# Narrow norm statistics, sample columns on their own, conditioning among the first tiles, and a later head norm in a fused conformer step

**Trace summary.** The page is one execution under the profiler, slowest core; times in us unless marked ns, Lnnn a source line. Parts: engine busy times, 40 slices in busy tenths (PEclk is TensorE's granted clock), DMA queues, the critical chain, the costliest instruction groups (busy, mean ns, idle before and its releaser), DMA issues.

```text
span 3041.4 us, 42533 instructions
## 1 busy us (share of the span) xinstructions
PE 2906.8 (96%) x17487; PEld 2820.1 (93%) x17487; DVE 1512.5 (50%) x2513; ACT 631.9 (21%) x824; POOL 153.2 (5%) x259
## 2 busy tenths in 40 slices
PE   5899999999987999999999999999899999999995
PEld 4799999999987998998998998999799999999995
DVE  6133333333357865854954945753443333333336
ACT  3111111111123122222222133331121111111112
POOL 0000000000000703003003000000000000000000
PEclk8999999999998999999999999999999999999998
DMA  6312122111112122212212214223101111111111
GB/s 236 138 70 69 69 69 74 70 69 69 69 43 78 58 54 66 96 47 80 82 47 82 87 65 140 86 94 123 42 29 48 41 48 41 41 48 41 41 48 59
DMA packets 83119, 217.39 MB, mean 71 GB/s; under 512 B 28352, under 2 KB 28480, under 8 KB 82496
## 3 DMA queue, kind: packets, MB, share of 16 engines
q1 hardware_dynamic: 83000, 215.86, 20.7%
q10 hardware_dynamic: 8, 0.00, 0.0%
HBM read 184.03 MB, written 31.81 MB: 71 GB/s over the span
## 4 chain that ended last, share of the span: by engine, by line
PE 91%; DVE 5%; DVEq 2%; issue 1%; ACT 0%; DMA 0%; SPq 0%; ACTq 0%
PE slots L676 84%; PE bank_x L928 1%; DVE work L1352 1%; DVE work L1361 1%; PE bank_x L769 1%; PE bank_x L902 1%; DVEq L1376 1%; PE slots L789 1%; DVE w_lo L1314 1%; PE bank_x L892 0%; PE bank_y L905 0%; DVEq L1405 0%; PE bank_y L882 0%; PE bank_y L780 0%; PE bank_y L929 0%
## 5 line engine op out<-in xcount | busy, mean ns | idle before, releaser
L676 PE MATMUL slots<-u_hi,w_hi 128*128 128x364 f32 (+1 forms) x4032 | 919.0, 336 | 25.6 <-DVE u_lo L1385 14.1
L676 PE MATMUL slots<-u_lo,w_hi 128*128 128x364 f32 (+1 forms) x4032 | 893.9, 330 | 0.0
L676 PE MATMUL slots<-u_hi,w_lo 128*128 128x364 f32 (+1 forms) x4032 | 891.2, 330 | 0.0
L676 PEld LDWEIGHTS slots<-u_hi,w_hi 128*128 128x128 f32 x4032 | 696.4, 190 | 56.8 <-issue 49.8
L676 PEld LDWEIGHTS slots<-u_hi,w_lo 128*128 128x128 f32 x4032 | 704.2, 189 | 0.0
L676 PEld LDWEIGHTS slots<-u_lo,w_hi 128*128 128x128 f32 x4032 | 703.0, 189 | 0.0
L1314 DVE TENSOR_TENSOR w_lo<-w_raw,w_hi 128x1024 fp32r<-128x1024 f32 x220 | 269.6, 1226 | 445.5 <-ACT w_hi L1020 445.1
L1020 ACT ACTIVATE w_hi<-w_raw 128x1024 fp32r<-128x1024 f32 x220 | 232.0, 1055 | 756.5 <-PE slots L676 746.2
L1319 DVE SCALAR_TENSOR_TENSOR y<-glu,w_dw,y 128x1024 f32<-128x1024 f32 x240 | 302.2, 1300 | 10.4 <-issue 0.9
L1319 DVE SCALAR_TENSOR_TENSOR x<-slots,m_g,x 128x728 f32<-128x728 f32 x368 | 257.7, 742 | 0.2 <-issue 0.2
L1417 DVE TENSOR_TENSOR work<-work,slots 128x1092 f32<-128x1092 f32 x44 | 56.9, 1292 | 399.9 <-PE slots L676 399.6
(11 more groups left out here) (253 smaller groups left out, 1740.9 us busy)
## 6 DMA issues: line engine op xcount, KB each, us to landing
w_raw<-w_units_dram SPq DMA_DIRECT2D x220, 512.0 KB, 3.5
ada<-ada_units_dram SPq DMA_DIRECT2D x64, 512.0 KB, 6.1
st<-state_dram SPq DMA_DIRECT2D x32, 257.0 KB, 4.7
C_s_out<-st SPq DMA_DIRECT2D x32, 257.0 KB, 5.3
x_keep<-x SPq DMA_DIRECT2D x1, 4368.0 KB, 12.7
ga_keep<-th SPq DMA_DIRECT2D x8, 546.0 KB, 5.9
gb_keep<-th SPq DMA_DIRECT2D x8, 546.0 KB, 6.5
th<-gb_keep SPq DMA_DIRECT2D x8, 546.0 KB, 4.8
```

What stands on the lines that cost most here:

```text
L676: last = pe.matmul(slots[:, s, g, 0:b - a], w_of(w), r[:, k, a:b], start=(k == 0 and q == 0), stop=(k == K - 1 and q == 2))
```

**Old kernel.**

| | before |
|---|---|
| median of three runs | 3043.61 us (3040.87 to 3044.27) |
| profiled execution, its own time | 3043.16 us |
| its span | 3041.4 us |
| TensorE busy | 2906.8 us (96%) |
| VectorE busy | 1512.5 us (50%) |
| ScalarE busy | 631.9 us (21%) |
| GpSimd busy | 153.2 us (5%) |
| last ending chain: TensorE, VectorE, its issue | 91%, 5%, 2% |
| mean granted TensorE clock | 0.98 |

**Reference program.**

```python
def _rmsnorm(x, g):
    xf = x.astype(jnp.float32)
    y = xf * lax.rsqrt(jnp.mean(xf * xf, axis=-1, keepdims=True) + EPS)
    return (y * g.astype(jnp.float32)).astype(x.dtype)
...
    mod = jax.nn.silu(c) @ w_ada + b_ada
    sh1, sc1, g1, sh2, sc2, g2, sh3, sc3, g3 = [t[:, None, :] for t in jnp.split(mod, N_MOD, axis=-1)]
    h = _rmsnorm(x, norm_ffn1) * (1 + sc1) + sh1
    x = x + 0.5 * g1 * _swiglu(h, w1_gate, w1_up, w1_down)
    u = _rmsnorm(x, norm_mix) * (1 + sc2) + sh2
    p = u @ w_in + b_in
...
    hm = _headnorm(hm, mh_norm).reshape(Bn, T, D_MLSTM).astype(x.dtype)
...
    x = x + g2 * (z @ w_out)
    h = _rmsnorm(x, norm_ffn2) * (1 + sc3) + sh3
    x = x + 0.5 * g3 * _swiglu(h, w2_gate, w2_up, w2_down)
...
    y_prompt = _rmsnorm(yp, final_norm)
    y_sample = _rmsnorm(ys, final_norm)
```

**Modification.**

- The squares of tile 0 go straight to the sum; VectorE adds those of tiles 1 to 5; those of tiles 6 and 7 are added by the mean matmul, which accumulates over three sources. It writes only 32 partitions for each of the three column groups, so that root and reciprocal work on 96 x 364 elements instead of 128 x 1,088. A second matmul, from one partition of each group, spreads the reciprocal root to all partitions.
- Norms 1 and 2 (before the mixer and before the second feed-forward part) scale the sample columns of all eight tiles together; the first tile's prompt columns and the last norm read the spread values from PSUM.
- Ahead of the first projection two of the four early conditioning rounds are left, and the matmul of the third; the rest lies between its tiles.
- The gate weights are loaded and split before the last down projection of the first feed-forward part.
- In the mixer the head norm that serves chunk 5 and the samples comes after the state updates of samples 6 and 7.

```diff
+STATS = 96
+ADDED = KT - 3
...
+            sp.wait_ge(wg_cleared, 1)
+            sp.dma_start(wg_raw[:, :, 0:4], t_in["w_if"][:, :, 0:4]).then_inc(gate_w_in, 16)
+            sp.dma_start(wg_raw[:, :, 32:36], t_in["w_if"][:, :, 4:8]).then_inc(gate_w_in, 16)
             with repeat(sp, FG - 1, (unit, 6), (batch, 1)):
...
+            def norm_statistics(p):
+
+                s = open_slot()
+                pe.wait_ge(sq_added, (p + 1) * ADDED)
+                for n, src in enumerate((ss, sq[0], sq[1])):
+                    if n:
+                        pe.wait_ge(sq_done, p * KT + KT - 2 + n)
+                    for g in range(3):
+                        last = pe.matmul(slots[32 * g:32 * g + 32, s, 0, 0:GW], mean[:, 0:32], src[:, g * GW:(g + 1) * GW],
+                                         start=(n == 0), stop=(n == 2))
+                last.then_inc(part_done, 1)
+                jobs.take_part()
+                s = open_slot()
+                pe.wait_ge(root_ready, p + 1)
+                for g in range(3):
+                    last = pe.matmul(slots[:, s, g, 0:GW], mean[32 * g:32 * g + 1, :], root_d[32 * g:32 * g + 1, :], start=True, stop=True)
+                last.then_inc(part_done, 1)
+                jobs.take_part()
+
             def ffn(p, ada_too):
-                at = {(1, 5): (modulate,), (2, 1): (fold_up,), (2, 2): (modulate,), (2, 6): (fold_up,), (2, 7): (modulate,),
+                at = {(1, 0): (fold_up,), (1, 1): (modulate,), (1, 2): (fold_up,), (1, 5): (modulate,), (2, 1): (fold_up,), (2, 2): (modulate,), (2, 6): (fold_up,), (2, 7): (modulate,),
                       (3, 3): (fold_up,), (3, 4): (modulate,), (3, 7): (fold_up,)} if ada_too else {}
...
-            reduce_features(ss, sq_added, KT)
+            norm_statistics(0)
             pe.wait_ge(cs_ready, 1)
             pe.wait_ge(fold_ready, 1)
-            for n in range(EARLY_ADA):
+            for n in range(2):
                 modulate()
                 fold_up()
+            modulate()
             ffn(0, True)
...
-                    if sqs.n >= 2:
-                        act.wait_ge(sq_added, sqs(-1))
-                    act.activation(sq[k % 2][:, 0:NT], x[:, k, 0:NT], ACT.Square).then_inc(sq_done, 1)
-                    sqs.add()
+                    if k > 2:
+                        act.wait_ge(sq_added, ADDED * p + k - 2)
+                    act.activation(sq[k % 2] if k else ss, x[:, k, :], ACT.Square).then_inc(sq_done, 1)
...
+            def norm_root():
+
+                s, done, _ = jobs.take_part()
+                act.wait_ge(part_done, done)
+                act.activation(root_d, slots[0:STATS, s, 0, 0:GW], ACT.Sqrt, bias=eps_d[0:STATS, 0:1], scale=1.0 / D ** 2).then_inc(slot_free[s], 1)
+
+            def norm_copy(p):
+
+                s, done, _ = jobs.take_part()
+                act.wait_ge(part_done, done)
+                if p:
+                    act.wait_ge(s_scaled, p)
+                act.activation(tile3(rstd), bank3(s), ACT.Copy).then_inc(slot_free[s], 1)
...
                 if after_squares:
                     after_squares()
-                root(rstd)
+                norm_root()
+                if p == 0:
+                    norm_copy(p)
...
+                    if p and k == 0:
+                        norm_copy(p)
+                        act.wait_ge(s_ready, p)
+                        act.activation(u_hi[:, :, NP:NT], smp.rearrange("p (k n) -> p k n", k=KT), ACT.Copy).then_inc(s_hi_done, 1)
...
+            def sum_tile(p, k):
+
+                if 1 <= k <= ADDED:
+                    dve.drain()
+                    dve.wait_ge(sq_done, KT * p + k + 1)
+                    dve.tensor_tensor(ss[:, 0:NT], ss[:, 0:NT], sq[k % 2][:, 0:NT], ALU.add).then_inc(sq_added, 1)
+
+            def reciprocal_of_root():
+
                 s, _, freed = jobs.take_part()
                 dve.drain()
                 dve.wait_ge(slot_free[s], freed)
-                dve.reciprocal(rstd[:, 0:NT], rstd[:, 0:NT])
-                dve.drain()
+                dve.reciprocal(root_d, root_d).then_inc(root_ready, 1)
+                s, done, freed = jobs.take_part()
+                dve.wait_ge(part_done, done)
+                return s, freed
...
+            def norm(p):
+
+                sh = mods[:, 3 * p * KT:(3 * p + 1) * KT, :]
+                all_k = smp.rearrange("p (k n) -> p k n", k=KT)
+                all_b = smp.rearrange("p (k b t) -> p k b t", k=KT, b=NB)
+                x_b = x[:, :, NP:NT].rearrange("p k (b t) -> p k b t", b=NB)
+                per = lambda ap: ap.unsqueeze(3).to_broadcast([P, KT, NB, TB])
+                dve.drain()
+                dve.tensor_tensor(all_b, x_b, per(m_a[:, p, :, 1:NV]), ALU.mult)
+                s, freed = reciprocal_of_root()
+
+                t = tn[0]
+                pair = lambda ap: ap[:, 0:2 * GW].rearrange("p (g n) -> p g n", g=2)
+                stt(pair(t), pair(x[:, 0, :]), m_a[:, p, 0, 0:1], slots[:, s, 0:2, 0:GW], ALU.mult, ALU.mult)
+                stt(t[:, 2 * GW:NP], x[:, 0, 2 * GW:NP], m_a[:, p, 0, 0:1], slots[:, s, 2, 0:LP], ALU.mult, ALU.mult).then_inc(t_ready, 1)
+                dve.tensor_tensor(all_k, all_k, slots[:, s, 2, LP:LP + NB * TB].unsqueeze(1).to_broadcast([P, KT, NB * TB]),
+                                  ALU.mult).then_inc(s_scaled, 1)
+                dve.drain()
+                dve.tensor_tensor(all_b, all_b, per(sh[:, :, 1:NV]), ALU.add).then_inc(s_ready, 1)
+
+                def scaled(k):
+                    dve.drain()
+                    stt(tn[k % 2][:, 0:NP], x[:, k, 0:NP], m_a[:, p, k, 0:1], rstd[:, 0:NP], ALU.mult, ALU.mult).then_inc(t_ready, 1)
+
+                def low(k):
+                    dve.wait_ge(hi_ready, p * KT + k + 1)
+                    return stt(u_lo[:, k, 0:NP], tn[k % 2][:, 0:NP], sh[:, k, 0:1], u_hi[:, k, 0:NP].bitcast(F32), ALU.add, ALU.subtract)
+
+                low(0)
+                dve.wait_ge(s_hi_done, p)
+                dve.tensor_tensor(u_lo[:, :, NP:NT], all_k, u_hi[:, :, NP:NT].bitcast(F32), ALU.subtract).then_inc(h_ready, 1)
+                dve.wait_ge(slot_free[s], freed)
+                scaled(1)
+                for k in range(2, KT):
+                    scaled(k)
+                    low(k - 1).then_inc(h_ready, 1)
+                low(KT - 1).then_inc(h_ready, 1)
+                dve.drain()
...
-                    normalise("ps" if i == 5 else "p")
+                    if i != 5:
+                        normalise("p")
                 elif stage == 2:
...
                     if i == 4:
                         sums.add()
+                    if i == 7:
+                        normalise("ps")
...
-            sum_tile(KT - 1)
-            reciprocal_of_root()
+            s, _ = reciprocal_of_root()
...
-                stt(work[:, 4 + k % 4, 0:NT], x[:, k, 0:NT], vecs[:, NORMF, k:k + 1], rstd[:, 0:NT],
-                    ALU.mult, ALU.mult).then_inc(out_ready, 1)
+                out, g = work[:, 4 + k % 4, :], vecs[:, NORMF, k:k + 1]
+                pair = lambda ap: ap[:, 0:2 * GW].rearrange("p (g n) -> p g n", g=2)
+                stt(pair(out), pair(x[:, k, :]), g, slots[:, s, 0:2, 0:GW], ALU.mult, ALU.mult)
+                stt(out[:, 2 * GW:NT], x[:, k, 2 * GW:NT], g, slots[:, s, 2, 0:NT - 2 * GW], ALU.mult, ALU.mult).then_inc(out_ready, 1)
```

More of the change, by code:

```diff
@@ L65 @@
 JOBS_FFN = 2 * FT + 8 * FG
-JOBS_BEFORE_MIXER = 1 + JOBS_FFN + 1 + 1
-JOBS_BEFORE_TAIL = 1 + JOBS_FFN + 1 + 1 + 8 * KT
+JOBS_BEFORE_MIXER = 2 + JOBS_FFN + 2 + 1
+JOBS_BEFORE_TAIL = JOBS_BEFORE_MIXER + 8 * KT
 MEANS_AFTER = (1, 4)
@@ L166, in trunk @@
         sg, prod, ss, rstd = (work[:, i] for i in (0, 1, 2, 3))
+        smp = work[:, 1, 0:KT * NB * TB]
+        root_d = work[0:STATS, 0, 0:GW]
         sq = [work[:, 4], work[:, 5]]
@@ L224, in trunk @@
         eps = own("eps", [P, 1])
+        eps_d = own("eps_d", [P, 1])
         one = own("one", [P, 1])
@@ L234, in trunk @@
         ada_bufs = [ada, ada_next]
-        wg_hi = place("wg_hi", [P, KT, 36], F32R, r_z)
-        wg_lo = place("wg_lo", [P, KT, 36], F32R, r_z + KT * 36 * 4)
-        wg_raw = place("wg_raw", [P, KT, 36], F32, r_z + 2 * KT * 36 * 4)
+        r_wg = r_z + 4 * TILE + 4096
+        wg_hi = place("wg_hi", [P, KT, 36], F32R, r_wg)
+        wg_lo = place("wg_lo", [P, KT, 36], F32R, r_wg + KT * 36 * 4)
+        wg_raw = place("wg_raw", [P, KT, 36], F32, r_wg + 2 * KT * 36 * 4)
         rows = place("rows", [P, KT, W], F32, r_y)
@@ L270, in trunk @@
         x_final = sem("x_final")
+        root_ready, s_scaled, s_ready, s_hi_done = (sem(n) for n in ("root_ready", "s_scaled", "s_ready", "s_hi_done"))
         hid_hi_done, hid_ready = sem("hid_hi_done"), sem("hid_ready")
@@ L446, in _ @@
             load_unit()
-            sp.wait_ge(wg_cleared, 1)
-            sp.dma_start(wg_raw[:, :, 0:4], t_in["w_if"][:, :, 0:4]).then_inc(gate_w_in, 16)
```

(72 more changed lines are left out.)

**Predicted.** TensorE was taken to stand still behind a serial chain through four engines at the norms. Gains of 19.5 us at three norms, 3 at the start and 3 in the mixer summed to 25.5: 3018 us, range 3010 to 3027.

**After the run.** New time over old: 0.989, so faster.

The kernel after takes 3009.65 us (median of 4 runs, 3008.75 to 3011.33) against 3043.09 us: ratio 0.989, 95% interval 0.9879 to 0.9902. The profiled execution has a span of 3007.3 us, 34.1 us less than before.

The account below looks back on a forecast made before the run.

Parts of the forecast that it names:

- the start: Before the first projections: they begin some 9 us earlier, conditioning between tiles gives back some 6; 3 us gained.
- the chain at the norms: Three norms behind the first: fewer sums, narrower mean matmul, root and reciprocal, less a spreading matmul; 6.5 us each, 19.5.
- The two sums: In each of these three norms: both sums of 1.3 us leave the path, 2.6 us less about 1.1 for a square.
- The sample columns: At the norms' first tiles: moved out of the tile loop, so VectorE no longer paces them; 0.5 us.
- The head norm: In the mixer: half of TensorE's 1.5 us wait on the state update returns in each of four heads; 3 us.
- The way to a slower time: Conditioning behind the norm's extra round trip starts loads late, stalling first tiles and units by over 30 us: 3050 us.

**Why the prediction was right on the cause and too low on the gain.**

The main cause is the shorter serial chain at the three norms behind the first: their stages, each from the last projections ahead of the norm to the long stretch of projections behind it or to the end, gave 22.7 of the 34.1 us by which the profiled execution's span fell (7.50, 8.40 and 6.77); the medians fell by 33.4, to 3009.65 us. With wide statistics put back alone these three stages lost 11.7 us, with the sample columns back in the tile loop two of them lost 5.4, and with the last two sums back on VectorE all three lost 3.0. That is 20.1 of the 22.7. About 1.3 us of the gain and about 1.1 of the 5.4 are TensorE's clock, as told below; the rest was not put to one part. The copy of tile 0's squares, 0.73 us, is gone, but stands in the chain of before at the last norm alone; VectorE's clearing of the gate weights, 0.3 us between the last two sums before the mixer, went with their earlier load. Neither was undone alone. Another 6.25 us came from the conditioning among the first tiles, and 3.6 us from the mixer, where the head norm's place is the cause.

The forecast failed in size at two terms of its sum, the start (3 us forecast, 6.25 measured) and the chain at the norms (19.5 forecast, 22.7 measured), and it put the clock at nothing.

- *The chain at a norm, 6.5 us each, 19.5 in all.* The mechanism was right, the size 3.2 us low, of which 1.3 are the clock. The reciprocal gave 4.5 us (6.95 to 2.44) where 4.6 were forecast. The matmul that spreads the result was priced at up to 3.55 us, the time of the wide mean matmul; it took 1.61. The Trainium skill, in "TensorE: Matmul & The Clock Gate", Part 3, says that small matmuls whose operands lie in different 32-row strips of the array run at the same time, as they do in different column strips; the traces agree, with 1.61 us for the three from one partition each, and 1.46 us for one source written to 32 partitions, against 3.55 us for the wide three, at granted clocks of 0.50, 0.50 and 0.58. The Trainium skill's table there gives 2.38 times for three column tiles; 3.55 to 1.46 is 2.4 times.
- *The two sums, 2.6 us less 1.1 for the square, counted in full at each norm.* True at the last norm alone, 2.0 us. In the two middle norms ScalarE's weight split and table load (1.04 and 1.28 us) lie beside them, and only 0.4 to 0.5 us were to be had. The prediction named this cover without pricing it.
- *The sample columns, 0.5 us, because VectorE no longer paces the tiles.* The term was too small, and its reason gave almost nothing. VectorE did pace them: in the chain of before its work fills the tiles of the norm before the mixer, 3.45 us each. But without it TensorE took nearly as long, with a granted clock of 0.77 over the first 12 us: 27.69 us before, 27.55 after. What the change took out lies ahead of the first tile: with the sample columns back in the loop, and tile 0 waiting for the copied values, the first projection came 11.1 us behind the reciprocal's start instead of 9.2, at both norms.
- *The start: projections 9 us earlier, 6 us given back by the conditioning that now stands among them, 3 gained.* This step failed: 3.0 us were given back, and the stage gained 6.25. The projections began 8.45 us earlier, near the forecast, and the last tile of the first pair of projections, behind all that was moved, started 5.4 us earlier (70.92 against 76.33). How the prediction came to 6 us it does not say. Ahead of the projections the round and a half, two folds and a conditioning matmul, had taken 1.88, 1.88 and 3.64 us, at a granted clock of 0.50; among them they took 0.95, 0.95 and 1.92, at 1.00. With the conditioning put back in front the start lost 8.1 us; the conditioning moved alone, in the kernel before, gained 4.65 us at the start and 5.7 in all (3039.17 against 3044.84).
- *The head norm, half of 1.5 us in each of four heads, 3 us.* The cause was right, the count was not: the last head had no such wait. Between the same matmuls of both traces the three others gained 2.2, 0.9 and 1.0 us; 1.6 of the first head's 2.2 lie behind the wait, where the granted clock was 0.72 before and 1.00 after. With the head norm put back alone the mixer lost 7.5 us, some 3 of them in the waits and the rest behind them, where the granted clock was 0.72 in all three heads.
- *The clock was not in the sum.* The second feed-forward part became 1.56 us shorter with no change to its work. TensorE waits about 2 us for a weight split at its beginning in both kernels, and the granted clock around it was 0.86 before and 1.00 after. With the conditioning moved alone, and so with the norms of before, it was 1.00 too; with the head norm put back alone, and so with the norms of after, it was 0.86. So this is no work of the new norms; whether the change had a part in it stays open. The same holds at the norm ahead of it: from the first projection its tiles took 28.91 us before and 27.63 after, with granted clocks of 0.75 and 0.86 over the first 12 us, and 28.97 at 0.74 with the head norm put back alone. These are the 1.3 us.
- *The way to a slower time*, conditioning loads that come late, did not happen: the third round did wait 2.33 us for its load, against 1.51 before, and that was all.

The sum of the misses by stage is 3.25 at the start, 3.2 at the norms, 1.6 in the second part and 0.6 in the mixer, 8.6 us of the profiled execution.

**What to carry to other kernels.**

When a statistic ends up the same on all partitions, compute root and reciprocal on as few columns as the array's column groups allow and spread the result with a second small matmul: here 4.5 us of reciprocal and 0.6 of root bought a matmul of 1.6 us. Small matmuls that do not belong to the chain can be cheaper between dense ones than in front of them: here by half against those that ran in front at a granted clock of 0.50 (1.92 against 3.64 us), and by nothing against those that ran there at 1.00 (1.93). Price a removed operation only after looking at what runs beside it: two sums of 1.3 us were worth 2.0 us at the one norm without a weight split beside it and half a microsecond at the others.

**What the runs showed of the hardware.**

- A wait of 1.5 us can cost twice its length. With the head norm put back in front of the state updates, TensorE's granted clock averaged 0.72 over the 6 us behind the wait, and nine matmuls took 2.90 us; in one head of the kernel before the same wait left the clock at 1.00, and they took 1.71. Of the two levels the low one, 1.2 GHz, was granted for part of the window.
- The same program meets this or not: behind the same wait the kernel before had 0.72 in its first head and 1.00 in the next two, and the kernel with the conditioning moved alone, whose mixer has the same code, 0.72, 1.00 and 0.72. Differences of 1.3 to 4.4 us stood in stages that a change did not touch, with another clock in them: with wide statistics the mixer, whose code was the same, ran 4.4 us shorter, 3.3 of them in its first 160 us, where a stretch had the clock at 1.00 instead of 0.85. A single profiled execution can't tell parts of 1 or 2 us from such draws unless the stage is cut out and its clock is read.
